# The delta rule's sample tile joins the second pair of prompt tiles

## The edit

The groups become (0, 1) and (2, 3, 4), and tile 4 gets slot 2 in every ring of buffers, and PSUM banks of its own for the levels. Its front follows that of tile 3, its level and its solution follow theirs. Its stepping is cut into five steps: 0 and 1 stand within and behind the stepping of tile 2, 2 and 3 within and behind that of tile 3, 4 (the update of the eight states) behind all. The outputs of the three tiles are normed and stored together. The first output weights get `first_hi` and `first_lo`, apart from `w_hi` and `w_lo`; ScalarE splits them behind the sample tile's `ml`, GpSimd behind the levels of the last group, ahead of the decay of the states. The split of the second output weights goes ahead of `cat_hi` on ScalarE.

```diff
-        vm = [at("vm0", R_XN + 2048, [P, NB, BD]), at("vm1", R_XN + 49152, [P, NB, BD])]
-        wq = at("wq", R_XN + 51200, [P, BH, NB, 2, NL])
+        put = region(R_NMIX)
+        vm = [put(f"vm{s}", [P, NB, BD]) for s in range(2)]
+        for name, ring in (("kd", kd), ("kbg", kbg), ("vb", vb), ("yv", yv), ("xi", xi)):
+            ring.append(put(name + "2", [P, BH, P]))
+        wq = at("wq", R_QK + 16384, [P, BH, NB, 2, NL])
...
+        first_hi = at("first_hi", R_QK, [P, CH, WC], F32R)
+        first_lo = at("first_lo", R_QK + 8192, [P, CH, WC], F32R)
...
-        GROUPS = [(0, 1), (2, 3), (4,)]
+        GROUPS = [(0, 1), (2, 3, 4)]
+        SLOT = [0, 1, 0, 1, 2]
+        Y_BANK, XI_BANK, XT_BANK = (0, 1, 6), (2, 3), (4, 5, 7)
...
             return [(lv, n) for lv in range(1, levels(group[0])) for n in members(group, lv)]
+        def members(group, lv):
+            return [n for n in group if lv < levels(n)]
...
                 for n in group:                       # pe_delta, the stepping
+                    if n == NT - 1:
+                        continue
+                    s = SLOT[n]
+                    pe.wait_ge(dl["uwc"], n + 1)
                     if n:
+                        pe.wait_ge(dl["s"], n)
+                        for h in range(BH):
+                            last = nc.tensor.matmul(quad(0)[:, h, :], wt[s][:, h, :], s_cur[:, h, :], start=True, stop=True)
+                        last.then_inc(dl["ws"], 1)
+                        if n >= 2:
+                            pe_delta_sample(pe, 2 * (n - 2))
+                        pe.wait_ge(dl["vn"], n)
+                        pe.wait_ge(dl["o"], n)
...
+                    last.then_inc(dl["os"], 1)
+                    if n >= 2:
+                        pe_delta_sample(pe, 2 * (n - 2) + 1)
+                if NT - 1 in group:
+                    pe_delta_sample(pe, 4)
...
+                    if n == 2:                        # act_delta
+                        act.wait_ge(dl["s_dve"], 1)
+                        nc.scalar.activation(vnt[:, 1]..., sample_bank[:, :, :, 1, :], ACT.Copy).then_inc(dl["s_act"], 1)
+                        act.wait_ge(dl["s_pe"], 2)
+                        nc.scalar.activation(ml[s][0:w], quad(4)[0:w], ACT.Copy).then_inc(dl["s_act"], 1)
+                        split_weights(act, NW1)
...
+                    if n == NT - 1:                   # dve_delta
+                        sample_states(dve)
+                        continue
+                    if n:
+                        dve.wait_ge(dl["ws"], n)
+                        tt(out=ml[s][:], in0=uu[s][:], in1=quad(0), op=ALU.subtract).then_inc(dl["vn"], 1)
+                    if n >= 2:
+                        sample_values_new(dve, n - 2)
+                    dve.wait_ge(dl["os"], n + 1)
...
+            split_lo_weights(pool, NW1)               # pool_mix, behind the levels
             pool.wait_ge(dl["s_pe"], 1)
             for h in range(BH):
-                tt(out=ss0[:, :, h, :], in0=ss0[:, :, h, :], in1=bc(eg[0]...
+                tt(out=ss0[:, :, h, :], in0=ss0[:, :, h, :], in1=bc(eg[SLOT[NT - 1]]...
...
         def sp_ffn(sp):
+            sp.wait_ge(dl["cat"], NT)
...
         def act_ffn(act, chain):
-            split_weights(act, NW1)
             act.wait_ge(dl["cat"], NT)
             act.wait_ge(kv_out, 16 * (NKV + 1))
+            split_weights(act, NW1 + 1)
...
-            for k in range(NW1, NW3):                 # pool_ffn
+            for k in range(NW1 + 1, NW3):
+                split_lo_weights(pool, k)
```

More of the change, by code:

```diff
@@ L265, in hybrid_step @@
             slots(n) for n in ("eg", "qd", "lt", "it", "kd", "kbg", "vb", "xt", "xi", "yv", "ml", "uu", "wt"))
-        vm = [at("vm0", R_XN + 2048, [P, NB, BD]), at("vm1", R_XN + 49152, [P, NB, BD])]
-        wq = at("wq", R_XN + 51200, [P, BH, NB, 2, NL])
+        put_main = put
+        put = region(R_NMIX)
+        vm = [put(f"vm{s}", [P, NB, BD]) for s in range(2)]
+        for name, ring in (("kd", kd), ("kbg", kbg), ("vb", vb), ("yv", yv), ("xi", xi)):
+            ring.append(put(name + "2", [P, BH, P]))
+        assert put.pos[0] <= R_NMIX + 4096 + 2048 + 4 * (CACHED + NB * QROWS) + 6 * NT * AD * 4
+        wq = at("wq", R_QK + 16384, [P, BH, NB, 2, NL])
+        SW = NB * NL
+        xt.append(at("xt2", R_E + 8192, [P, BH, SW]))
+        uu.append(at("uu2", R_E + 8192 + 512, [P, BH, SW]))
+        put = region(R_E + 9216 + 8192)
+        ml.append(put("ml2", [P, BH, P]))
+        for name, ring in (("eg", eg), ("lt", lt), ("it", it)):
+            ring.append(put(name + "2", [P, BH, SW]))
+        put = put_main
         vnt = put("vnt", [P, 3, BH, NB * NL])
         s_cur = put("s_cur", [P, BH, BD])
-        gcol = put("gcol", [P, 2, 4, BH])
-        ost = put("ost", [P, 2, 2, BH])
+        gcol = put("gcol", [P, 3, 4, BH])
+        ost = put("ost", [P, 3, 2, BH])
         ss0 = at("ss0", R_W + 40960 - 16384, [P, NB, BH, BD])
@@ L784, in hybrid_step, with turn_bank @@
         dl = {n: S_("delta_" + n) for n in names.split()}
-        sample_bank = bank[0][:, 0:2 * BH * NB * NL].rearrange("p (h b k l) -> p h b k l", h=BH, b=NB, k=2)
-        STATE_BANKS = (6, 2)
+        sample_bank = bank[3][:, 0:2 * BH * NB * NL].rearrange("p (h b k l) -> p h b k l", h=BH, b=NB, k=2)
+        STATE_BANKS = (6, 4)
+        def turn_bank(n):
+            return 7 if n < 2 else 0
         def cum(n):
@@ L798, in level_steps @@
         def level_steps(group):
-            return [(lv, n) for lv in range(1, levels(group[0])) for n in group]
+            return [(lv, n) for lv in range(1, levels(group[0])) for n in members(group, lv)]
+        def members(group, lv):
+            return [n for n in group if lv < levels(n)]
         step_no = {}
@@ L816, in front @@
             def front(n):
-                (t0, w), s = TILES[n], n % 2
+                (t0, w), s = TILES[n], SLOT[n]
                 cols = slice(t0, t0 + w)
-                if n in (2, 4):
+                if n == 2:
                     pe.wait_ge(dl["o"], n)
@@ L848, in pe_delta @@
                 for n in group:
-                    w, s = TILES[n][1], n % 2
+                    w, s = TILES[n][1], SLOT[n]
                     pe.wait_ge(dl["x0"], n + 1)
@@ L865, in pe_delta @@
                 for lv, n in level_steps(group):
-                    w, s, q = TILES[n][1], n % 2, step_no[lv, n]
+                    w, s, q = TILES[n][1], SLOT[n], step_no[lv, n]
                     pe.wait_ge(dl["ml"], q + 1)
@@ L872, in pe_delta @@
                     for h in range(BH):
-                        last = nc.tensor.matmul(quad(s, w, w)[:, h, :], ml[s][0:w, h, 0:w], xi[s][0:w, h, 0:w], start=True, stop=True)
+                        last = nc.tensor.matmul(quad(Y_BANK[s], w, w)[:, h, :], ml[s][0:w, h, 0:w], xi[s][0:w, h, 0:w], start=True, stop=True)
                     last.then_inc(dl["y"], 1)
-                    if n != group[-1]:
+                    if n != members(group, lv)[-1]:
                         continue
-                    for m in group:
-                        s, q = m % 2, step_no[lv, m]
+                    for m in members(group, lv):
+                        w, s, q = TILES[m][1], SLOT[m], step_no[lv, m]
                         pe.wait_ge(dl["yc"], q + 1)
@@ L881, in pe_delta @@
                             if lv < levels(m) - 1:
-                                nc.tensor.matmul(quad(2 + s, w, w)[:, h, :], xt[s][0:w, h, 0:w], yv[s][0:w, h, 0:w], start=True, stop=True)
-                            last = nc.tensor.matmul(quad(4 + s, w, w)[:, h, :], yv[s][0:w, h, 0:w], xt[s][0:w, h, 0:w], start=True, stop=True)
+                                nc.tensor.matmul(quad(XI_BANK[s], w, w)[:, h, :], xt[s][0:w, h, 0:w], yv[s][0:w, h, 0:w], start=True, stop=True)
+                            last = nc.tensor.matmul(quad(XT_BANK[s], w, w)[:, h, :], yv[s][0:w, h, 0:w], xt[s][0:w, h, 0:w], start=True, stop=True)
                         last.then_inc(dl["xy"], 1)
                 for n in group:
-                    w, s = TILES[n][1], n % 2
+                    w, s = TILES[n][1], SLOT[n]
                     pe.wait_ge(dl["xu"], step_no[levels(n) - 1, n] + 1)
@@ L896, in pe_delta @@
                     last.then_inc(dl["uw"], 1)
[L897 to L900, removed]
-                        if n:
[L902 to L916, removed]
@@ new lines, in pe_delta @@
+                for n in group:
+                    if n == NT - 1:
[11 more added lines that the diff above has]
+                        pe.wait_ge(dl["o"], n)
+                    vn = ml[s] if n else uu[s]
+                    for h in range(BH):
+                        if n:
+                            nc.tensor.matmul(quad(1)[:, h, :], qd[s][:, h, :], s_cur[:, h, :], start=True, stop=False)
+                        nc.tensor.matmul(quad(1)[:, h, :], it[s][:, h, :], vn[:, h, :], start=n == 0, stop=True)
```

(161 more changed lines are left out.)

4 lines of the change are left out of this document (removed).

## The computation

```python
def gated_delta_rule(q, k, v, g, beta, s0):        # chunked; prompt: s0 = 0; sample: 8 states
    ...
    kb = kc * bc[..., None]
    lower = jnp.where(strict, jnp.einsum('bhnid,bhnjd->bhnij', kb, kc) * decay, 0.0)
    a_mat = jnp.eye(c, dtype=jnp.float32) + lower
    rhs = jnp.concatenate([vc * bc[..., None], kb * jnp.exp(gcum)[..., None]], axis=-1)
    sol = lax.linalg.triangular_solve(a_mat, rhs, left_side=True, lower=True, unit_diagonal=True)
    u, w = sol[..., :dv], sol[..., dv:]
    ...
    def step(state, inp):
        qd, kd, uc, wc, att, cd = inp
        v_new = uc - jnp.einsum('bhck,bhkv->bhcv', wc, state)
        out = jnp.einsum('bhck,bhkv->bhcv', qd, state) + jnp.einsum('bhij,bhjv->bhiv', att, v_new)
        state = state * cd[..., None, None] + jnp.einsum('bhck,bhcv->bhkv', kd, v_new)
        return state, out

def decoder_layer(x, ...):
    ...
    o, s_fin = gated_delta_rule(dq, dk, dv, g, beta, s0.astype(jnp.float32))
    o = rms_norm(o, delta_norm_w) * jax.nn.silu(bz...)
    b_out = o.reshape(b, t, B_HEADS * B_VAL_DIM)
    h = x + jnp.concatenate([a_out, b_out], axis=-1) @ w_out
    hn = rms_norm(h, norm_ffn_w)
    y = h + peer(hn...)
    return y, k_buf, v_buf, conv_state, s_fin
```

## Where the time went without the edit

| what | us |
|---|---|
| time before, median of 3 runs | 2309.12 (2304.73 to 2314.86) |
| the profiled execution, its own time | 2308.13 |
| its span | 2306.3 |
| busy: PE / DVE / POOL / ACT | 2050.8 / 1583.5 / 1159.3 / 771.7 |
| mean granted TensorE clock, of full speed | 0.947 |

### Profiler output for the unedited kernel

One profiled execution on the slowest core, in us unless ns is written; L12 is line 12 of the kernel. 1 busy time (PEld: TensorE's weight loads), 2 busy tenths in 40 slices (PEclk: granted clock), 3 DMA queues, 4 the chain that ended last, 5 costly groups with the idle time before them and its releaser, 6 DMA issues.

```text
span 2306.3 us, 34698 instructions
## 1 busy us (share of the span) xinstructions
PE 2050.8 (89%) x12706; PEld 1908.5 (83%) x12706; DVE 1583.5 (69%) x3094; ACT 771.7 (33%) x1228; POOL 1159.3 (50%) x632
## 2 busy tenths in 40 slices
PE   5999878786768897999998888889989999999998
PEld 5989744575748896998888887889979999999998
DVE  2478443344433202779986999994469999999996
ACT  3223133323221323444444334333323333333332
POOL 2336000031113232477676343437788888888884
PEclk9999787988958898999999999999989999999999
DMA  5664354243523254477778567769979998999894
GB/s 183 214 224 158 133 160 160 66 164 156 190 76 122 85 230 166 145 243 225 233 236 272 214 237 263 257 239 367 364 273 315 320 318 309 309 319 313 313 325 139
DMA packets 176598, 520.95 MB, mean 226 GB/s; under 512 B 15153, under 2 KB 86065, under 8 KB 170705
## 3 DMA queue, kind: packets, MB, share of 16 engines
q1 hardware_dynamic: 136560, 290.94, 36.7%
q0 software_dynamic: 36864, 134.23, 17.5%
q10 hardware_dynamic: 3056, 94.24, 10.7%
HBM read 456.81 MB, written 128.49 MB: 254 GB/s over the span
## 4 chain that ended last, share of the span: by engine, by line
DVE 42%; PE 40%; issue 6%; POOL 4%; DMA 4%; ACT 4%; SPq 0%; ACTq 0%; DVEq 0%; PEldq 0%; POOLq 0%
DVE acc_g L1883 10%; DVE act_l L1867 9%; PE bank L2241 6%; PE bank L2242 6%; PE bank L2243 6%; DVE one L1561 6%; DVE one L1560 5%; DVE rows_g L1731 3%; POOL u_lo L1706 3%; PE twin L2241 2%; PE twin L2243 2%; PE twin L2242 2%; PE twin L492 1%; PE bank L511 1%; DMA w_raw<-wpq 1%
## 5 line engine op out<-in xcount | busy, mean ns | idle before, releaser
L1706 POOL TENSOR_TENSOR u_lo<-u_raw,u_hi 128x1024 fp32r<-128x1024 f32 x128 | 316.4, 2472 | 330.4 <-ACT u_hi L1686 329.8
L2241 PE MATMUL bank<-hn_hi,u_hi 128*128 128x416 f32 x1024 | 374.6, 366 | 33.4 <-POOL u_lo L1706 32.5
L1911 POOL TENSOR_TENSOR v_lo<-v_raw,v_hi 128x1024 fp32r<-128x1024 f32 x128 | 336.6, 2631 | 70.4 <-ACT v_hi L1836 69.2
L2242 PE MATMUL bank<-hn_lo,u_hi 128*128 128x416 f32 x1024 | 363.6, 355 | 0.0
L2243 PE MATMUL bank<-hn_hi,u_lo 128*128 128x416 f32 x1024 | 362.1, 354 | 0.0
L1883 DVE SCALAR_TENSOR_TENSOR acc_g<-rows_g,coef,acc_g 128x1024 f32<-128x1024 f32 x127 | 289.9, 2282 | 17.1 <-DMA rows_g<-ev,idx_g 16.6
L2242 PE MATMUL bank<-a_lo,v_hi 128*128 128x416 f32 x768 | 269.1, 350 | 0.0
L2241 PE MATMUL bank<-a_hi,v_hi 128*128 128x416 f32 x768 | 269.1, 350 | 0.0
L2243 PE MATMUL bank<-a_hi,v_lo 128*128 128x416 f32 x768 | 269.0, 350 | 0.0
L2241 PEld LDWEIGHTS bank<-hn_hi,u_hi 128*128 128x128 f32 x1024 | 196.0, 191 | 49.1 <-POOL u_lo L1706 46.3
L1867 DVE TENSOR_TENSOR act_l<-act_l,gin 128x416 f32<-128x416 f32 x128 | 229.2, 1791 | 0.6 <-DMA act_l<-acts_dram 0.5
(11 more groups left out here) (414 smaller groups left out, 4629.3 us busy)
## 6 DMA issues: line engine op xcount, KB each, us to landing
u_raw<-eu SPq DMA_DIRECT2D x128, 512.0 KB, 4.9
v_raw<-ev SPq DMA_DIRECT2D x128, 512.0 KB, 4.7
k_s<-kc ACTq DMA_DIRECT2D x29, 1104.0 KB
v_s<-vc ACTq DMA_DIRECT2D x29, 1104.0 KB
acts_dram<-act_c SPq DMA_DIRECT2D x128, 208.0 KB, 3.9
gates_dram<-gst ACTq DMA_DIRECT2D x8, 3328.0 KB, 12.3
gin<-gates_dram SPq DMA_DIRECT2D x32, 832.0 KB, 8.1
act_l<-acts_dram SPq DMA_DIRECT2D x64, 416.0 KB, 5.6
```

Of the source, the lines that this page charges most:

```text
L1706: nc.gpsimd.tensor_tensor(out=u_lo[s][:], in0=u_raw[2 * (x % 2) + s][:], in1=u_hi[s][:].bitcast(F32), op=ALU.subtract).then_inc(dn["ulo"], 1)
L1911: nc.gpsimd.tensor_tensor(out=v_lo[f % 4][:], in0=v_raw[f % 4][:], in1=v_hi[f % 4][:].bitcast(F32), op=ALU.subtract).then_inc(dn["vlo"], 1)
L2241: nc.tensor.matmul(out, ah, bh, start=first and i == 0, stop=False)
L2242: nc.tensor.matmul(out, ah, bl, start=False, stop=False)
```

## A guess before measuring

The prediction took a serial chain, not an engine's load, as the bound: 62 us go and 42 come back, about 20 gained up to cat, plus 4 behind it, 24 in all, giving 2285 us, range 2269 to 2301.

## On the chip

Run time stayed within half a per cent, down by 0.42%.

| what | before | after |
|---|---|---|
| median of 20 runs each, us | 2309.47 (2290.03 to 2316.21) | 2299.11 (2288.50 to 2304.83) |
| ratio, 95% interval | | 0.9958 (0.9942 to 0.9974) |
| span of the profiled execution, us | 2306.3 | 2294.9 |
| first decay of the delta rule to last store of `cat`, us | 217.7 | 214.5 |
| last store of `cat` to first add on `X`, us | 25.7 | 20.5 |

The kernel became 0.4% faster, about 10 us; 24 were forecast. In the two profiled executions 3.2 us of the 11.4 lie ahead of the first decay (469.3 us before, 466.1 after), where the kernels are alike; 3.2 lie in the delta rule and 5.3 between `cat` and the residual add. Behind that add the two executions agree within 0.3 us.

What follows compares the result with a forecast made beforehand.

Steps and rivals of the forecast that it cites:

- the serial chain as what sets the end: Sample group alone, from its seeds to the split of cat: about 62 us that all later work waits for.
- the split of `cat`: Behind cat: cat_lo takes 13.61 us beside two GpSimd splits; moving one ahead gains 4 us.
- nothing is given back later: Behind the split of cat: the 24 us pass down whole, since later stages only start earlier.
- what comes back inside the second group: Second group: the sample tile's work returns as 42 us against the 62 removed, gaining about 20 us up to cat.
- the third front, to the first level product: Second group: a third front, following that of tile 3 in the same banks, adds about 6 us.
- its level: Second group: the level of the third front adds 1 us.
- its solution: Second group: the third front's solution, ahead of tile 2's first step, adds 3 us.
- tile 2's step with the reads of the sample's states: Second group: the state reads add 7 us, if they run at the prompt's rate of 0.91 us for eight.
- small steps in tile 3's step: Second group: the small steps add 2 us.
- update of the eight states: Second group: adds 12 us, as VectorE pays two adds of 1.30 us together and a spread for each head.
- norms of three tiles: Second group: output norms of three tiles add 11 us; two of them lay within the removed 62.
- the way to lose: Mixed stretch: low clock, reads 14 us, prompt steps doubled, update waiting for GpSimd; about 2312 us, no separate chance given.

## Afterwards

### Why 24 us were forecast and 10 came

**What was right.** The direction, the serial chain as what sets the end, the split of `cat` (4 us forecast, 5.2 measured: 13.6 to 8.4) and that nothing is given back later (0.3 us). The group that held the sample tile alone, 61.6 us from its first instruction to the last store of `cat`, did go.

**What failed is the sum of what comes back inside the second group.** It was put at 42 us. The chains of the two traces give 59.4, against 61.7 that lay behind the last prompt tile's step before, so the merge left 2.3 us from the end of tile 3's front to the last store of `cat`, where 20 were forecast. Another 0.9 us of the gain lie in tile 3's front itself, which the change does not touch. (A tile's front is its preparation; its triangular matrix is then inverted in levels, the solution applies the inverse, and a step takes the state past the tile.)

| piece added to the second group | forecast, us | measured, us |
|---|---|---|
| the third front, to the first level product | 6 | 10.4 |
| its level | 1 | 1.1 |
| its solution | 3 | 4.2 |
| tile 2's step with the reads of the sample's states | 7 | 15.1 |
| small steps in tile 3's step | 2 | 0.2 |
| update of the eight states | 12 | 17.1 |
| norms of three tiles | 11 | 11.4 |

**The main cause is the price of the state reads, put at 7 us if they run at the prompt's rate.** With tile 2's step around them it is 8 of the 17 us that the sum lacks. They did not run at that rate: 64 instructions took 13.45 us at a granted clock of 0.50 in the middle of prompt work, against 13.84 when they stood alone. They lie whole on the path: with 4 reads in place of 32 the last store of `cat` came 11.6 us sooner. The forecast took it that the low clock before the change would not come along with the reads. With the waits ahead of them filled by other products the reads began at full clock, and it fell 1.4 us into them; they still took 12.3 us. In that run a read came every 0.11 us at full clock and every 0.21 at the lower level, so all 64 at full clock would take about 7 us, an estimate from the first of these rates: the price was right for a clock that was not granted. With 64 streamed columns in place of 8 they took the same time, 13.55 us. What in these reads holds the clock down stays open: neither width nor a warm start cured it. The forecast named a low clock through the mixed stretch as the way to lose, with the reads at 14 us and the update waiting for GpSimd. That came about in large part, but it did not eat the whole gain: the prompt's own steps doubled only for the first products, and the shorter split of `cat` stayed.

**The low clock also costs around the reads.** Tile 2's own first product took 2.0 us for 0.9, its later products 4.25 for 3.0.

**The update of the states was priced by the wrong engine.** The forecast put it at 12 us by VectorE's adds and spreads; it took 17.1. TensorE's 16 products for it already lay end to end in the kernel before, 13.95 us at a granted clock of 0.50, as its chain of waits has them:

```profile
667.11 3.70 PE bank L953 x4
670.82 3.41 PE twin L953 x4
674.23 3.41 PE bank L953 x4
677.64 3.43 PE twin L953 x4
```

In the changed kernel, with GpSimd's decay moved out from beside it, the update still took 15.8 us, as these products took 13.0 in a row, all but the first 1.1 us at low clock.

**The two parts of the change did not add up, and only a part of that is shown to be their doing.** Without the split buffers the merged group brought `cat` 5.8 us sooner than before, counted from tile 2's front, and with them 3.3. The buffers alone brought nothing up to `cat` and 3.1 us behind it. In the whole change GpSimd splits the first weights just ahead of the states' decay, which then runs beside VectorE's update. With that split moved ahead the update took 15.8 us for 17.1, so about half of the 2.5 us is GpSimd's. The rest goes with the clock: without the split buffers the update took 14.7 us, and eight of its products ran at a clock of 0.92. Why the clock fell later there is not shown. The Trainium skill, SBUF — State Buffer, section Who interferes with whom, says that a VectorE instruction with two SBUF inputs contends with a GpSimd instruction that reads SBUF. The trace agrees: a piece of `cat_lo` took 1.28 us alone and 4.77 beside GpSimd's split.

**The third front**, 6 us forecast and 10.4 measured, was under-priced because ScalarE's order was left out: the turned keys of the small tile took TensorE 3.2 us, most of it at the low clock (1.9 before, at full clock), then twelve scaled copies took ScalarE 3.1, and only behind these came its copies for tiles 2 and 3 that the first level waits for.

### What to carry to other kernels

Moving work in among other work removes its waits, not its own time: price it at the rate that it ran at, until a trace shows it faster. Check in the chain what the moved work stands ahead of on every engine, as a small tile's copies can hold up two full tiles. Before a piece is priced by one engine, look whether another's instructions lie end to end in it. And when two parts of a change both use an engine's idle time, time each alone.

### What the hardware showed beside this

TensorE stayed at its lower level, 1.2 GHz, through 15.00 us of 15 busy, and fell to it from 2.4 GHz in the midst of unbroken work. In the update 16 products of 512 columns that use 32 of the 128 rows lay end to end for 13.0 us, and from 1.1 us on the granted clock was 0.50. The Trainium skill, TensorE: Matmul & The Clock Gate, section What's actually happening, puts it so: "the default state is throttled, and activity releases the throttle". This case's trace differs for the state reads: the engine was at work throughout, and the clock came back only after them, 3 us into the prompt's own products (2.8 to 5.9 us behind the reads in the six kernels with the merged group). A busy TensorE in a profile is thus no sign of full clock; the granted clock has to be read beside it.
